# Moving the loads and the normalisation of six token tiles from the start of a fused transformer kernel to behind its first query units

## What was changed

Token tiles 0 to 3 are loaded and normalised at the start as before. The loads of tiles 4 to 7 and of both context tiles are issued by ScalarE's queue after its casts of the first two query weight units. Tiles 4 to 7 are normalised after the first chunk's casts and the next two weight units; the two context tiles after that, when the second chunk's queries begin. In these later stretches VectorE measures tile t before it finishes the scale of tile t-1. The transposes and casts of the context move from the second query unit of the second chunk to the fourth. TensorE's program changes in nothing else.

```diff
-    for t in range(TT + CTT):
-        hat(t)
+    for t in range(TPC):
+        act_token_hat(k, act, on, t)
+        if t == 0:
+            act_load(k, act, TPC - 1)
     for s in range(2):
         act_weights(k, act, on, s)
+    for t in range(TPC, TT + CTT):
+        act_load(k, act, t)
+
+
+def act_later_tokens(k, act, on, first, end):
+    for t in range(first, end):
+        act_token_hat(k, act, on, t)
...
+def dve_later_tokens(k, dve, on, first, end):
+    for t in range(first, end + 1):
+        if t < end:
+            src, _, landed = token_tile(k, t)
+            on.wait_ge(*landed.at("in"))
+            dve_measure(k, dve, on, src, P, D, False, "x", t)
+        if t > first:
+            dve_scale(k, dve, on, P, False, "x", t - 1)
...
-    for t in range(TT + CTT):
-        hat(t)
-        if t == TT - 1:
-            mod(1)
+    for t in range(TPC):
+        dve_token_hat(k, dve, on, t)
+    mod(1)
     dve_mod(k, dve, on, 0, 1, 2)
...
-CTX_AT = (1, 1)
+CTX_AT = (3, 1)
...
                 act_turn_chunk(k, act, on, "project", int(i == 3), scale, shift, nothing)
                 for s in (2, 3) if i == 0 else (4,):
                     act_weights(k, act, on, s)
+                if i == 0:
+                    act_later_tokens(k, act, on, TPC, TT)
+            if (i, c) == (0, 1):
+                act_later_tokens(k, act, on, TT, TT + CTT)
...
                 dve_turn_chunk(k, dve, on, "project", int(i == 3))
                 for s in (2, 3) if i == 0 else (4,):
                     dve_weights(k, dve, on, s)
+                if i == 0:
+                    dve_later_tokens(k, dve, on, TPC, TT)
+            if (i, c) == (0, 1):
+                dve_later_tokens(k, dve, on, TT, TT + CTT)
```

More of the change, by code:

```diff
@@ L865, in token_tile, with act_load, act_token_hat, act_start @@
     return k.ctx_raw[:, t - TT, :], k.XHc[:, t - TT, :], k.ctx_in[t - TT]
-def act_start(k, act, on):
+def act_load(k, act, t):
     x = k.a["x"][0].rearrange("(t p) d -> p t d", p=P)
     ctx = k.a["ctx"][0].rearrange("(t p) d -> p t d", p=P)
[L872 to L883, removed]
+    dst, _, landed = token_tile(k, t)
+    act.dma_start(dst, x[:, t, :] if t < TT else ctx[:, t - TT, :]).then_inc(*landed.inc("in"))
+def act_token_hat(k, act, on, t):
+    src, dst, _ = token_tile(k, t)
+    act_root(k, act, on, P, "x", t)
+    scale, bias = scale_bias(k, P, False, "x", t)
+    on.wait_ge(*k.scaled.at("x", t))
+    act.activation(dst, src, ACT.Identity, bias=bias, scale=scale).then_inc(*k.hat_ok.inc("x", t))
+def act_start(k, act, on):
     on.wait_ge(*k.consts_ok.at())
     for t in range(3):
-        load(t)
+        act_load(k, act, t)
     on.wait_ge(*k.cols_ok.at(2))
@@ L892, in act_start, with dve_token_hat @@
     act.activation(k.lam[:, 2:4], k.lam[:, 0:2], ACT.Exp).then_inc(*k.act_done.inc("lam"))
-    for t in range(TT + CTT):
-        hat(t)
+    for t in range(TPC):
+        act_token_hat(k, act, on, t)
+        if t == 0:
+            act_load(k, act, TPC - 1)
     for s in range(2):
         act_weights(k, act, on, s)
+    for t in range(TPC, TT + CTT):
+        act_load(k, act, t)
+def act_later_tokens(k, act, on, first, end):
+    for t in range(first, end):
+        act_token_hat(k, act, on, t)
+def dve_token_hat(k, dve, on, t):
+    src, _, landed = token_tile(k, t)
+    on.wait_ge(*landed.at("in"))
+    dve_measure(k, dve, on, src, P, D, False, "x", t)
+    dve_scale(k, dve, on, P, False, "x", t)
+def dve_later_tokens(k, dve, on, first, end):
+    for t in range(first, end + 1):
+        if t < end:
+            src, _, landed = token_tile(k, t)
+            on.wait_ge(*landed.at("in"))
+            dve_measure(k, dve, on, src, P, D, False, "x", t)
+        if t > first:
+            dve_scale(k, dve, on, P, False, "x", t - 1)
 def dve_start(k, dve, on):
@@ L919, in dve_start @@
     dve.tensor_scalar(k.lam[:, 4:5], k.lam[:, 4:5], -LAM_INIT, None, ALU.add).then_inc(*k.lam_ok.inc())
[L921 to L925, removed]
     def mod(part):
```

## The computation

```python
def modulate(h, shift, scale):
    return layer_norm(h) * (1.0 + scale) + shift

sh1, sc1, g1, sh2, sc2, g2 = modulation(cond_lat, ada_w[i], ada_b[i])   # silu(c) @ ada_w + ada_b
u = modulate(h, sh1, sc1)
mc = modulation(cond_ctx, ada_w[i], ada_b[i])
uc = modulate(hc, mc[0], mc[1])
p = u @ w_in[j]
q = rope_2d(heads_qk(p[..., Q0:K0]), row, col)
k = rope_2d(heads_qk(p[..., K0:V0]), row, col)
v = heads_v(p[..., V0:])
kvc = uc @ w_in[j][:, K0:]
...
# attention, convolution, Fourier mixing, MLPs and the second block follow
```

## Where the time went without the edit

| | before |
|---|---|
| median of 3 runs | 3226.71 us (3226.66 to 3228.03) |
| the profiled execution | 3224.83 us, span 3223.0 us |
| TensorE (PE) busy | 3115.0 us, 97% |
| VectorE (DVE) busy | 2090.9 us, 65% |
| ScalarE (ACT) busy | 1281.1 us, 40% |
| granted TensorE clock, mean | 0.991 |
| DMA, the slice of the first 80 us | 0.7 of 16 engines, 235 GB/s |

### One profiled run, no edit

The page is one execution under the profiler, slowest core; times in us unless marked ns, Lnnn a source line. Parts: engine busy times, 40 slices in busy tenths (PEclk is TensorE's granted clock), DMA queues, the critical chain, the costliest instruction groups (busy, mean ns, idle before and its releaser), DMA issues.

```text
span 3223.0 us, 36439 instructions
## 1 busy us (share of the span) xinstructions
PE 3115.0 (97%) x14583; PEld 2564.0 (80%) x14583; DVE 2090.9 (65%) x2721; ACT 1281.1 (40%) x1866; POOL 914.4 (28%) x477
## 2 busy tenths in 40 slices
PE   7999999999999999989999999998998999999997
PEld 2888888778888888777788888887887788888886
DVE  4726588577777776776755655556897565555555
ACT  4411487363333333444533333335146533333332
POOL 0101234244444442403434344321001042222210
PEclk9999999999999999999999999998999999999999
DMA  7426321312332332110111111111121111111111
GB/s 235 146 102 200 96 60 44 111 39 93 104 105 95 102 105 79 36 53 27 53 51 48 48 51 53 53 59 47 40 73 54 39 53 53 53 53 53 53 59 53
DMA packets 190483, 235.73 MB, mean 73 GB/s; under 512 B 9671, under 2 KB 149562, under 8 KB 190314
## 3 DMA queue, kind: packets, MB, share of 16 engines
q1 hardware_dynamic: 173338, 172.90, 17.4%
q10 hardware_dynamic: 8352, 30.41, 2.6%
q0 software_dynamic: 8624, 30.09, 2.6%
HBM read 217.64 MB, written 15.73 MB: 72 GB/s over the span
## 4 chain that ended last, share of the span: by engine, by line
PE 80%; DVE 10%; ACT 6%; issue 2%; DMA 1%; POOL 1%; SPq 0%; DVEq 0%; ACTq 0%; POOLq 0%
PE psum L629 25%; PE psum L631 25%; PE psum L630 25%; DVE page_r L640 2%; PE psum L1342 2%; DVE small L779 2%; ACT temp L960 1%; ACT page_r L635 1%; DVE U_lo L640 1%; DMA page<-in_ada_w_dram 1%; DVE H L1622 1%; ACT U_hi L635 1%; PE psum L1317 1%; PE psum L1318 1%; PE psum L825 1%
## 5 line engine op out<-in xcount | busy, mean ns | idle before, releaser
L629 PE MATMUL psum<-U_hi,page_r 128*128 128x512 f32 x2108 | 832.9, 395 | 29.6 <-DVE page_r L640 14.1
L630 PE MATMUL psum<-U_lo,page_r 128*128 128x512 f32 x2108 | 825.0, 391 | 0.0
L631 PE MATMUL psum<-U_hi,page_r 128*128 128x512 f32 x2108 | 824.6, 391 | 0.0
L640 DVE TENSOR_TENSOR page_r<-page,page_r 128x1024 fp32r<-128x1024 f32 x231 | 328.7, 1428 | 344.4 <-ACT page_r L635 336.0
L629 PEld LDWEIGHTS psum<-U_hi,page_r 128*128 128x128 f32 x2108 | 398.3, 189 | 127.8 <-DVE page_r L640 20.5
L635 ACT CAST page_r<-page 128x1024 fp32r<-128x1024 f32 x322 | 335.8, 1046 | 383.4 <-PE psum L631 97.3
L631 PEld LDWEIGHTS psum<-U_hi,page_r 128*128 128x128 f32 x2108 | 398.2, 189 | 84.2
L630 PEld LDWEIGHTS psum<-U_lo,page_r 128*128 128x128 f32 x2108 | 398.5, 189 | 80.2
L629 PE MATMUL psum<-page_r,act_page_r 128*128 128x512 f32 x1176 | 457.5, 389 | 0.0
L630 PE MATMUL psum<-page_r,act_page_r 128*128 128x512 f32 x1176 | 457.5, 389 | 0.0
L2395 ACT ACTIVATE temp<-psum 128x512 f32<-128x512 f32 x192 | 114.6, 597 | 851.5 <-PE psum L631 807.8
(11 more groups left out here) (334 smaller groups left out, 4306.3 us busy)
## 6 DMA issues: line engine op xcount, KB each, us to landing
page<-in_mlp_w_dram SPq DMA_DIRECT2D x128, 512.0 KB, 4.1
page<-in_ada_w_dram SPq DMA_DIRECT2D x48, 512.0 KB, 4.8
page<-in_w_in_dram SPq DMA_DIRECT2D x38, 512.0 KB, 4.1
page<-in_w_up_dram SPq DMA_DIRECT2D x32, 512.0 KB, 4.1
page<-in_w_down_dram SPq DMA_DIRECT2D x32, 512.0 KB, 4.3
ada_land<-in_ada_w_dram ACTq DMA_DIRECT2D x24, 512.0 KB, 4.4
sum_page<-in_ada_w_dram ACTq DMA_DIRECT2D x12, 512.0 KB, 5.5
act_page<-in_ada_w_dram ACTq DMA_DIRECT2D x12, 512.0 KB, 9.4
```

The source lines that it names most:

```text
L629: pe.matmul(out, l_hi, r_hi, start=start, stop=False, skip_group_check=read_between)
L630: pe.matmul(out, l_hi, r_lo, start=False, stop=False, skip_group_check=read_between)
L631: return pe.matmul(out, l_lo, r_hi, start=False, stop=stop, skip_group_check=read_between)
L640: return dve.tensor_tensor(lo, src, hi.bitcast(F32), ALU.subtract).then_inc(*k.lo.inc(*key))
```

## Expected

Up to about 55 us a loop between ada_w loads and TensorE was taken to bound the kernel. The terms, 6.6 - 1.1 - 4 - 1 = 0.5 us gained, were called 1.2 us for overlapping waits: 3225.5 us from 3226.7, range 3220.5 to 3230.5.

## Measured

The edit hardly moved the run time (+0.23%).

The changed kernel takes 3234.78 us (median of 10 runs, 3233.03 to 3236.66), beside 3227.95 us for the kernel before in runs on the same chips (10 runs, 3226.07 to 3230.85). The ratio is 1.0023, with a 95% interval of 1.0015 to 1.0031: about 7 us slower.

The account below looks back on a forecast made before the run.

Parts of the forecast that it names:

- The ada_w loop: Up to about 55 us, ada_w loads through three rotating pages alternate with TensorE; without six token tiles, about 6.6 us gained.
- Six load issues on ScalarE: On ScalarE's queue ahead of the first casts of U, 0.33 us each, partly under a running cast: 1.1 us lost.
- Normalising four tokens between the halves: Between first-half casts and second-half transposes: last token about 2 us late, ropes then add 2 us of waiting; 4 us lost.
- The late context: Context's lows come late behind 4 us of extra VectorE work and may hold its key product for about 1 us.
- The other way: TensorE absorbs the middle delays and keeps the front's whole 6.6 us: 3219.5 us; faster by over 0.2% had chance 0.10.
- Slower by over 0.2%: Outcome for the whole kernel's time, chance 0.04, beside 0.86 for within 0.2% and 0.10 for faster.
- the forecast's sum: Whole kernel: front gain less issues, four late tokens and late context, 6.6 - 1.1 - 4 - 1 = 0.5 us gained.

## Review

### Why the prediction was wrong

The forecast was 3225.5 us (3220.5 to 3230.5 us), no change that can be told; the kernel came out at 3234.78 us, against 3227.95 us for the kernel before on the same chips. Offsets below are starts of the same instruction in the two traces, after less before.

**The main cause is that the context's low parts reach the first head's context key product too late.** The changed kernel normalises the two context tiles when the second half's queries begin and makes their low parts only ahead of the fourth query's rope. (A low part is what the fp32r high part of an operand leaves over; VectorE makes it slice by slice, eight slices to a product.) TensorE stood ready at 128.15 us, VectorE came to them at 129.66 us. TensorE waited 2.07 us, and from the fourth slice on it went at 0.90 us a slice, the pace at which ScalarE scales and casts one, where 0.36 us would do: ScalarE had stopped behind three slices, its three temporaries full until VectorE came. Then some matmuls of the next head ran at 1.2 GHz. From the last low of the second half to the second head's context product the offset went from +0.97 to +7.90 us, 6.9 us: 0.85 us up to the product, where TensorE waited for the second late context token ahead of its transposes (0.64 us idle), 2.2 us with the wait at the first slice, 2.5 us over the eight slices, 1.3 us behind them. With those low parts one query unit earlier and nothing else touched, the second head's product started 5.07 us earlier and the kernel took 3230.28 us. With the context loaded and normalised at the start and only the four token tiles late, nothing was lost there, and the kernel took 3228.55 us. With the context alone late, 5.5 us were lost in that stretch; that kernel took 3232.16 us, of which the trace shows 2.78 us above the kernel before at the second head and the rest behind 350 us. With the six loads issued by SyncE and the context as late as ever, 7.1 us were lost there.

Point by point:

- *The ada_w loop gains 6.6 us once the token tiles leave it.* Right in mechanism and nearly in size: loads of 4.2 to 4.8 us instead of up to 7.34 us, the last product 5.74 us earlier, the first two weight casts 5.4 us. (The working's own 54.4 less 48 is 6.4, not 6.6.)
- *Six load issues on ScalarE cost 1.1 us.* Mis-sized: 3.5 us. A price of 0.33 us, read where a single issue stood alone, was put on six in a row; the first four took 3.19 us. With the loads issued by SyncE, ScalarE went from the weight cast to the first cast of U in 0.96 us instead of 4.45 us. In the run with the low parts earlier the same six cost 2.7 us.
- *Normalising four tokens between the halves, and the ropes behind them, costs 4 us.* Right in mechanism, less in size: the offset went from -1.87 us at the first cast of U to +0.97 us at the last low of the second half, 2.8 us. TensorE waited 0.81 us for the last token and ScalarE 1.68 us for a temporary, where 2 us had been put on each.
- *The late context may hold its key product for about 1 us.* This is the step that failed: 6.9 us. Three things were left out. VectorE waits for ScalarE in lock step through the two context tokens and the rope behind them (1.49 and 1.80 us idle). The third key weight unit of that stretch is itself bound to a page that is freed late: low part at 119.26 us, load of 4.21 us, cast, low part again at 125.93 us, two ada_w products of 1.3 us, and only then the context. And the price of coming late is not the wait of the first slice alone: ScalarE, held up by its three full temporaries, starts its fourth slice only at 130.11 us, and from there on the slices follow at 0.90 us, with the clock behind it.
- *The other way, keeping the whole front gain for 3219.5 us.* It did not come: the waits were not taken up but grew. The low-clock stretch of the kernel before (granted clock 0.83 from 30 to 40 us) did go (1.00), but others came, from 56 us and from 131 us on. Slower by over 0.2% had been given a chance of 0.04.

In the terms of the forecast's sum, 6.6 - 1.1 - 4 - 1 = 0.5 us gained, the trace has 5.36 - 3.49 - 2.84 - 6.93 = -7.90 us at the second head, beside 6.8 us between the medians; the last term is most of the miss.

The chain of waits of the changed kernel from 118 us on (start us, duration us, what) shows the failed step in full:

```profile
119.26 1.24 DVE page_r L640
120.51 4.21 DMA page<-in_w_in_dram
124.74 1.06 ACT page_r L635
...
127.07 1.29 DVE row_g L699
...
128.45 1.28 DVE row_g L699
129.74 0.35 DVE Uc_lo L640
...
130.22 0.36 PE psum L629
...
131.72 0.49 PE psum L629
...
132.63 0.48 PE psum L629
```

SyncE's load starts only when the unit before it is done, the two `row_g` products stand ahead of the context in VectorE's program, and from 131.6 us each slice waits for a low part.

The low clock is a consequence and a small part. In the first 350 us it was seen twice in the changed kernel, about 56 to 63 us and 131 to 138 us. The first cost nothing: ScalarE's first scaling of U started 1.87 us earlier than before, its last 1.86 us (65.36 us, before 67.22 us). In the run with the low parts one unit earlier the first stretch was still there (0.93 and 0.90 over 40 to 60 and 60 to 80 us) and the second was not (1.00 over 120 to 140 us). The second one's own share is 1.3 us: from the eighth slice of the first head to the second head took 12.61 us in the changed kernel and 11.27 us before. Over the slices it set nothing: with the context alone late the clock was low earlier in the product, and the eight slices took 5.01 us, in the changed kernel 5.02 us.

Open is why the six issues cost what they do, and what moves the offsets behind 350 us, where the profiled executions end up to 6 us further behind the one before than they stood at the second head. Whether more temporaries, which would let ScalarE run on ahead of VectorE, would take away the slow pace was not tried.

### What to carry to other kernels

Work that leaves a latency-bound start must be placed by the moment at which its result is read, not by when its input can be there: follow the engine that makes the result through everything its program puts ahead, including the loads that wait for that same engine. A product whose operand is made slice by slice pays the maker's pace on every slice that is left once it catches up with it, here 0.90 us against 0.36 us, 2.5 us in all, as much as the first wait; and the maker is no further ahead than its temporaries let it be. When a load queue is moved, price the issues from a row with as many in a row, and look for the next load that will stand behind them.

### What was not expected of the hardware

Issues of a DMA by ScalarE have no fixed price. One alone took 0.33 us (at 14.23 us in the kernel before); four of 512 KB in a row took 3.19 us in the changed kernel, 2.06 us in the run with the low parts earlier and 1.92 us in the one with the context at the start, and ScalarE's next activation started behind the last issue. What sets the price these runs do not show. The Trainium skill ("DMA: Bandwidth & Descriptors", section "Issuing engines are not separate DMA queues") calls the time on the issuing sequencer usually small beside the transfer. In the changed kernel it was 0.8 us for one of four token loads that took 9.9 us to land (median), so that holds, and yet 3.5 us of the 4.3 us of six issues delayed the first cast of U.

The same section of the Trainium skill says that issuing from several engines at once only saves that sequencer time. The trace agrees: with the six loads on SyncE's queue ScalarE was free 3.5 us sooner, but the transfers shared the same time either way: the fourth query weight unit took 13.3 us to land with all on one queue and 15.7 us with the six on ScalarE's. The kernel took 3234.08 us, beside 3234.78 us.

TensorE's granted clock fell to its lower level, 1.2 GHz, about a microsecond after TensorE had stood 2.07 us and taken up work again. With the context alone late it stood 1.90 us, and the clock was low within half a microsecond of its going on. In the run where it had stood 0.58 us and then ran without gaps, the clock stayed at 2.4 GHz.
